# TensorE's order moved at five places of a hybrid pooling and recurrence block, one wait split, and the last three weight slabs loaded to another place

**Profile.** One profiled execution on the slowest core, in us unless ns is written; L12 is line 12 of the kernel. 1 busy time (PEld: TensorE's weight loads), 2 busy tenths in 40 slices (PEclk: granted clock), 3 DMA queues, 4 the chain that ended last, 5 costly groups with the idle time before them and its releaser, 6 DMA issues. The chain is left out here.

```text
span 301.8 us, 3867 instructions; the slowest of 8 cores (299.8 to 301.8 us)
## 1 busy us (share of the span) xinstructions
PE 293.2 (97%) x1538; PEld 249.6 (83%) x1538; DVE 199.7 (66%) x231; ACT 133.0 (44%) x159; POOL 1.3 (0%) x7
## 2 busy tenths in 40 slices
PE   7999999999999999999999999999999999999993
PEld 7788878888888888988888888878888889888872
DVE  0699779959997448467345767695566856524683
ACT  2999365231525524626545322434141440504562
POOL 0000000000000000001000000000000000000000
PEclk9999999999999999999999999999999999999999
DMA  6993571412045463475574321452441418342151
GB/s 150 321 331 115 193 199 63 138 71 72 0 114 180 144 189 141 118 227 153 136 244 125 115 91 69 151 178 55 156 130 79 135 76 269 113 175 72 62 147 70
DMA packets 12833, 42.00 MB, mean 139 GB/s; under 512 B 1552, under 2 KB 2832, under 8 KB 12816
## 3 DMA queue, kind: packets, MB, share of 16 engines
q1 hardware_dynamic: 12528, 41.24, 43.2%
q10 hardware_dynamic: 288, 0.52, 0.8%
HBM read 41.23 MB, written 0.52 MB: 138 GB/s over the span
## 5 line engine op out<-in xcount | busy, mean ns | idle before, releaser
L520 DVE TENSOR_TENSOR w_lo<-w_raw,w_hi 128x1024 fp32r<-128x1024 f32 x55 | 66.8, 1224 | 52.0 <-ACT w_hi L346 50.5
L346 ACT ACTIVATE w_hi<-w_raw 128x1024 fp32r<-128x1024 f32 x55 | 58.1, 1059 | 45.5 <-DMA w_raw<-w_units 11.3
L858 PE MATMUL BW<-v_hi,h_hi 128*128 128x512 f32 x128 | 51.9, 406 | 0.0
L858 PE MATMUL BW<-v_lo,h_hi 128*128 128x512 f32 x128 | 50.0, 391 | 0.0
L858 PE MATMUL BW<-v_hi,h_lo 128*128 128x512 f32 x128 | 49.9, 390 | 0.0
L399 ACT ACTIVATE v_pre<-BW,rin 128x512 f32<-128x512 f32 x14 | 9.6, 689 | 58.5 <-PE BW L858 58.4
L858 PEld LDWEIGHTS BW<-v_lo,h_hi 128*128 128x128 f32 x128 | 24.0, 188 | 5.3
L858 PEld LDWEIGHTS BW<-v_hi,h_lo 128*128 128x128 f32 x128 | 24.1, 189 | 4.3
L858 PEld LDWEIGHTS BW<-v_hi,h_hi 128*128 128x128 f32 x128 | 24.1, 188 | 4.2
L380 ACT ACTIVATE FS<-FS 128x1024 f32<-128x1024 f32 x8 | 8.5, 1062 | 19.4 <-DVE FS L571 19.3
L581 DVE TENSOR_TENSOR_SCAN FS<-FS,zero 128x896 f32<-128x896 f32 x8 | 16.2, 2020 | 0.3
(11 more groups left out here) (191 smaller groups left out, 528.4 us busy)
## 6 DMA issues: line engine op xcount, KB each, us to landing
w_raw<-w_units SPq DMA_DIRECT2D x63, 512.0 KB, 4.2
rinB<-gains SPq DMA_DIRECT2D x3, 512.0 KB, 5.8
w_raw<-w_first SPq DMA_DIRECT2D x7, 192.0 KB, 10.0
kT<-x_t SPq DMA_DIRECT2D x2, 512.0 KB, 8.2
v_own<-x_t SPq DMA_DIRECT2D x1, 512.0 KB, 10.3
S<-x_t SPq DMA_DIRECT2D x1, 512.0 KB, 10.0
Q<-x_t SPq DMA_DIRECT2D x1, 512.0 KB, 10.7
tok<-x_t SPq DMA_DIRECT2D x1, 512.0 KB, 11.7
```

What stands on the lines that cost most here:

```text
L346: act.activation(split_target(unit, w_hi, v_hi), raw(n), ACT.Copy).then_inc(hi_ready, 1)
L520: dve.tensor_tensor(split_target(unit, w_lo, v_lo), raw(n), split_target(unit, w_hi, v_hi).bitcast(f32), ALU.subtract).then_inc(lo_ready, 1)
L858: mm = pe.matmul(BW[:, t % 2 * HALF:(t % 2 + 1) * HALF], x[:, k, tile], w[:, cols], start=(k == 0 and i == 0), stop=(k == KT - 1 and i == ...
```

**Starting point.**

| what | value |
|---|---|
| time, median of 3 runs | 304.61 us (304.15 to 324.61) |
| time of the profiled execution | 303.62 us |
| span of the profiled execution, slowest core | 301.8 us (cores 299.8 to 301.8) |
| PE busy | 293.2 us, 97% |
| PE weight loads busy | 249.6 us, 83% |
| VectorE busy | 199.7 us, 66% |
| ScalarE busy | 133.0 us, 44% |
| DMA | 42.00 MB, mean 139 GB/s |
| granted clock, mean per core | 0.996 to 0.999 |

**Reference program.**

```python
D_MODEL = 1024; SEQ = 1024; BATCH = 1; DEPTH = 1; POOL_WINDOWS = (2, 4, 8, 16); HEAD_DIM = 128; CHUNK = 64

def causal_multiscale_pool(u, pool_w, pool_scale):
    ...                       # trailing mean over 2, 4, 8, 16 positions minus the token, one per group
    mixed = jnp.einsum('btgc,gcd->btgd', pooled - ug, pool_w)
    return mixed.reshape(B, T, D_POOL) * pool_scale

def hgrn2_chunked(q, k, v, log_f):
    # S_t = diag(f_t) S_{t-1} + k_t v_t^T, o_t = S_t^T q_t
    ...

def hybrid_layer(x, norm_g, w_in, pool_w, pool_scale, lb, rec_norm_g, w_out):
    h = rmsnorm(x, norm_g)
    proj = jnp.einsum('btd,de->bte', h, w_in)
    # pool_in, pool_gate, q, f_logit, i_in, rec_gate = six slices of 1024 columns
    ...
    y_pool = causal_multiscale_pool(pool_in, pool_w, pool_scale) * jax.nn.silu(pool_gate)
    f = lb + (1.0 - lb) * jax.nn.sigmoid(f_logit)
    rec = hgrn2_chunked(heads(jax.nn.silu(q)), heads(1.0 - f), heads(i_in), heads(jnp.log(f)))
    rec = rec * lax.rsqrt(jnp.mean(rec * rec, axis=-1, keepdims=True) + EPS)
    ...
    y_rec = rec.reshape(B, T, D_REC) * rec_norm_g * jax.nn.silu(rec_gate)
    y = jnp.concatenate([y_pool, y_rec], axis=-1)
    return x + jnp.einsum('bte,ed->btd', y, w_out)

# output: rmsnorm(hybrid_layer(...), final_norm_g)
```

**Patch.** Five places of TensorE's order move. Token piece 4 comes after the whole of tile V(1, 1) instead of ahead of its last part. Level 4 comes after own unit rg 5 instead of ahead of it. Output slab 6 goes from ahead of V(1, 7) to behind it, with "state(1, 6)" and the first norm moved into that tile. Slab 8 goes behind the second readout and its norm, and state(1, 7) between slabs 6 and 7. The transposes of the second readout come behind slabs 8, 9 and 10 in one piece. Head F 3 waits for one half of the broadcast norm (rinB) before its first matmul and for the other half before the first matmul of its second bank. The output units of the recurrent branch wait for the high part of y at their start and for the low part at their second product. The loads of the last three slabs (OUT[13] to OUT[15]) go to the place of the key tiles, each with a semaphore of its own, once all state steps are done, where before they waited for a raw place to be split.

```diff
--- before.py
+++ after.py
@@ -58,15 +58,15 @@
     + [("evac", 5), ("chain", 5), ("split", ("V", 1, 2)), ("F", 6, 0, 7), ("turn", 5), ("F", 6, 7, 8), ("evac", 6), ("chain", 6), ("split", ("V", 1, 3)),
        ("F", 7, 0, 7), ("turn", 6), ("F", 7, 7, 8),
        ("evac", 7), ("chain", 7), ("V", 1, 0, 0, 8)]
-    + own("pw", 0, 1) + [("pgain",), ("pwout",), ("V", 1, 1, 0, 2), ("turn", 7), ("keys",), ("V", 1, 1, 2, 7), ("tok", 4), ("V", 1, 1, 7, 8)]
+    + own("pw", 0, 1) + [("pgain",), ("pwout",), ("V", 1, 1, 0, 2), ("turn", 7), ("keys",), ("V", 1, 1, 2, 8), ("tok", 4)]
     + own("rg", 0, 1) + [("level", 0), ("state", 1, 1), ("V", 1, 2, 0, 4), ("level", 1), ("V", 1, 2, 4, 8), ("level", 2)]
-    + own("rg", 2, 3, 4) + [("state", 1, 2), ("tok", 5), ("V", 1, 3, 0, 4), ("level", 3), ("V", 1, 3, 4, 8), ("level", 4)]
-    + own("rg", 5, 6, 7) + [("rgout",), ("state", 1, 3), ("V", 1, 4, 0, 4), ("level", 5), ("V", 1, 4, 4, 8)]
+    + own("rg", 2, 3, 4) + [("state", 1, 2), ("tok", 5), ("V", 1, 3, 0, 4), ("level", 3), ("V", 1, 3, 4, 8)]
+    + own("rg", 5) + [("level", 4)] + own("rg", 6, 7) + [("rgout",), ("state", 1, 3), ("V", 1, 4, 0, 4), ("level", 5), ("V", 1, 4, 4, 8)]
     + out(0, 1, 2) + [("state", 1, 4), ("level", 6), ("V", 1, 5, 0, 4), ("level", 7), ("V", 1, 5, 4, 8)]
     + out(3, 4, 5) + [("state", 1, 5), ("level", 8), ("V", 1, 6, 0, 6), ("read", 0), ("V", 1, 6, 6, 8)]
-    + out(6) + [("state", 1, 6), ("rms", 0), ("V", 1, 7, 0, 6), ("yturn", 0), ("V", 1, 7, 6, 8)]
-    + [("seed", 0)] + out(7) + [("state", 1, 7), ("seed", 1)] + out(8) + [("read", 1), ("rms", 1)] + out(9, 10) + [("yturn", 1), ("split", OUT[13])]
-    + out(11, 12, 13) + [("res", 0)] + out(14, 15)
+    + [("rms", 0), ("V", 1, 7, 0, 4), ("state", 1, 6), ("V", 1, 7, 4, 6), ("yturn", 0), ("V", 1, 7, 6, 8), ("seed", 0)]
+    + out(6) + [("state", 1, 7)] + out(7) + [("seed", 1), ("split", OUT[10]), ("read", 1), ("rms", 1)] + out(8, 9, 10)
+    + [("yturn", 1), ("split", OUT[13])] + out(11, 12, 13) + [("res", 0)] + out(14, 15)
 )
 
 
@@ -105,6 +105,8 @@
 EARLY = [("F", 3), ("V", 0, 0), ("F", 4), ("V", 0, 1), ("V", 0, 2)]
 SPLITS = EARLY + [step[1] for step in STEPS if step[0] == "split"]
 SPLIT_AT = {unit: n for n, unit in enumerate(SPLITS)}
+LATE = SPLIT_AT[OUT[13]]
+assert SPLITS[LATE:] == OUT[13:]
 
 
 def build_program(nc, x_t, x_own, w_first0, w_first, w_units, gains, ident_in, masks_in, rcount_in, out_ap):
@@ -202,6 +204,7 @@
         x_half_loaded = sem("x_half_loaded")
         first_loaded = [sem(f"first_loaded{k}") for k in range(KT)]
         w_loaded = [sem(f"w_loaded{i}") for i in range(RAW)]
+        late_loaded = [sem(f"late_loaded{i}") for i in range(3)]
         gain_loaded = sem("gain_loaded")
         xres_loaded = sem("xres_loaded")
         out_stored = [sem(f"out_stored{h}") for h in range(2)]
@@ -235,6 +238,8 @@
 
         def raw(n):
 
+            if n >= LATE:
+                return kT_flat[:, (n - LATE) * KT * P:(n - LATE + 1) * KT * P]
             return w_raw[:, n % RAW * KT * P:(n % RAW + 1) * KT * P]
 
         def split_target(unit, ring, values):
@@ -285,6 +290,8 @@
             for n, unit in enumerate(SPLITS):
                 if n < RAW:
                     sp.wait_ge(flo_ready, (3, 6, 8)[n])
+                elif n >= LATE:
+                    sp.wait_ge(s_done, 2 * PT)
                 else:
                     sp.wait_ge(hi_ready, n - RAW + 1)
                     sp.wait_ge(lo_ready, n - RAW + 1)
@@ -303,7 +310,7 @@
                 if unit == OUT[6]:
                     sp.wait_ge(tok_turned, 6)
                     sp.dma_start(tok[:], x_own).then_inc(xres_loaded, 16)
-                sp.dma_start(raw(n), w_units[n]).then_inc(w_loaded[n % RAW], 16)
+                sp.dma_start(raw(n), w_units[n]).then_inc(late_loaded[n - LATE] if n >= LATE else w_loaded[n % RAW], 16)
             sp.wait_ge(fin_ready[1], 1)
             sp.dma_start(out_ap[:, HALF:D], og[:, HALF:D]).then_inc(out_stored[1], 16)
             for h in range(2):
@@ -335,7 +342,10 @@
 
             def split(unit):
                 n = SPLIT_AT[unit]
-                act.wait_ge(w_loaded[n % RAW], 16 * (n // RAW) + 16)
+                if n >= LATE:
+                    act.wait_ge(late_loaded[n - LATE], 16)
+                else:
+                    act.wait_ge(w_loaded[n % RAW], 16 * (n // RAW) + 16)
                 if unit[0] != "V":
                     if RING_AT[unit] >= RING:
                         act.wait_ge(unit_done, RING_AT[unit] - RING + 1)
@@ -822,7 +832,7 @@
                 if k0 == 0:
                     pe.wait_ge(hi_ready, n + 1)
                     if h == 3:
-                        pe.wait_ge(rinb_ready, 2)
+                        pe.wait_ge(rinb_ready, 1)
                     elif h == 6:
                         pe.wait_ge(v_kept, TT)
                     else:
@@ -833,6 +843,8 @@
                         if k == 0 and i == 2:
                             pe.wait_ge(lo_ready, n + 1)
                         for t in (0, HALF):
+                            if h == 3 and k == 0 and i == 0 and t:
+                                pe.wait_ge(rinb_ready, 2)
                             mm = pe.matmul(F_BANK[h][:, t:t + HALF], w[:, slot, cols], x[:, k, t:t + HALF],
                                            start=(k == 0 and i == 0), stop=(k == KT - 1 and i == 2), skip_group_check=True)
                 if k1 == KT:
@@ -913,13 +925,15 @@
                     if branch:
                         if pair == 0:
                             pe.wait_ge(seeded, half + 1)
-                        pe.wait_ge(ylo_ready, pair // 2 + 1)
+                        pe.wait_ge(yhi_ready, pair // 2 + 1)
                     elif half == 0 and pair == 0:
                         pe.wait_ge(yp_ready, 1)
                         pe.wait_ge(tok_lo, 4)
                     t_hi, t_lo = ((m_hi3, m_lo3), (y_hi, y_lo))[branch]
                     for i, (a, w) in enumerate(((t_hi, w_hi), (t_lo, w_hi), (t_hi, w_lo))):
-                        if i == 2:
+                        if i == 1 and branch:
+                            pe.wait_ge(ylo_ready, pair // 2 + 1)
+                        elif i == 2:
                             pe.wait_ge(lo_ready, n + 1)
                         for e in range(2):
                             mm = pe.matmul(OWN[:, cols], a[:, 2 * pair + e, :], w[:, slot, e * HALF:(e + 1) * HALF],
```

**Estimate beforehand.** The prediction took TensorE, busy for 97% of the span, as the bound. Five pauses summed to 1.3 us by listed waits, about 1.55 at most; with some 0.2 us possibly back, it expected 1.2 us less: 303.4 us, range 302.4 to 304.7.

**Outcome.** The kernel needs nearly the same time, 0.35% less.

The changed kernel takes 303.36 us (median of 11 executions) where the kernel before takes 304.17 us (median of its 11 executions in the same comparisons). The ratio of the two is 0.9965, with a 95% interval of 0.9954 to 0.9976. The medians differ by 0.81 us; by the ratio the gain is 1.06 us (0.73 to 1.40, the ends of the interval times 304.17). It is small but clear of the noise, and far inside 2%. In some executions a few cores had a lower granted clock and took longer, so the ratios are taken over the others, and the first series of experiments, in which cores 6 and 7 had a granted clock of 0.905 in nearly all executions, those of the kernel before too, is read from the spans of cores 0 to 3.

What follows compares the result with a forecast made beforehand.

Steps and rivals of the forecast that it cites:

- What bounds the kernel: Whole kernel: TensorE sets the time, busy for 97% of the span, so only short pauses can be won back.
- The pauses in the middle: Token piece 4, level 4 and head 3: by starts TensorE loses about 0.45, 0.29 and 0.3 us, nearly all winnable.
- the listed waits: TensorE's waits in the profile: 0.3 us at token piece 4 for VectorE's key copy, 0.2 at head 3 for the norm's broadcast.
- the sum with the listed values: All five TensorE pauses, token piece 4 and head 3 taken as listed: 1.3 us; by starts about 1.55 at most.
- The pauses in the tail: Second yturn and slab 12: TensorE loses 0.24 and 0.27 us, the latter for the low part of y; nearly all should go.
- What comes back: At slab 12: some 0.2 us pause may remain, as VectorE has two 1.2 us slab splits before the low part of y.
- only keeps pace: Last slabs: they load earlier, but TensorE did not wait for their split; this only matches a TensorE 1 us ahead.
- strongest way to the other side: Splits of slabs 10 to 15 bunch behind the second readout's norm; last three slabs wait about 1 us each: 306.5 us.

**Why the prediction was right, and where a step of it was off.**

The main cause of the measured gain is the three changes in the middle of the kernel, not the new tail. With token piece 4 and level 4 moved behind more matmuls and head 3's wait split by bank, and nothing else, the kernel took 302.72 us against 303.75 us, a ratio of 0.9965 (interval 0.9953 to 0.9977). That is the ratio of the whole change, 0.9965 (0.9954 to 0.9976). With the tail alone changed (the new order from slab 6 on, the wait for y by high and low part, and the new place of the last three slabs) the ratio was 1.0005 (0.9996 to 1.0014).

**What bounds the kernel.** The prediction said that TensorE sets the time, busy for 97% of the span, and that only its short pauses can be won. That held: the work stayed the same, and the matmuls of each core ended earlier by what TensorE waited less.

**The pauses in the middle.** The prediction read 0.45 us at token piece 4, 0.29 at level 4 and about 0.3 at head 3 from the distances between starts, about 1.05 us, where the list of waits gave 0.3 and 0.2 for two of them and nothing for level 4. With the three middle parts alone every one of the eight cores took 1.1 us less (254.8 where it had been 255.9 us, from the transposes of the first norm to the last matmul). In another trace of the same kernel five of six cores did so too, and the sixth won only 0.5 us, because its last two slabs landed in 4.5 and 4.3 us. The starts were right and the listed waits too short. The forecast, however, was taken nearer to the sum with the listed values, 1.3 us, than to the one by starts, 1.55.

**The pauses in the tail.** The prediction had 0.24 us at the second yturn and 0.27 us at slab 12. Both went, but a pause costs a little more than itself. Before, the pair of matmuls right behind the pause at slab 12 took 0.55 us from start to start where 0.46 is full pace, and the transposes of the second yturn took 0.41 us where they now take 0.36. With the tail alone changed, cores whose slab 12 landed early won 0.7 us.

**What comes back.** This is the step that was off, in its size and in its cause. The prediction gave back some 0.2 us at slab 12, because VectorE has two slab splits of 1.2 us ahead of the low part of y. The pause came there, but 0.26 to 0.70 us of it, on four of eight cores, and slab 14 was late too on two of them. With the last four slabs not loaded at all, and VectorE's order the same, the low part of y was ready 0.3 us early, no core had a pause and all took 254.1 us, so VectorE's order alone is not the cause. The cause is that slab 12's load lands late: 5.1 to 5.5 us after its issue on the four cores with the pause, 3.3 to 3.5 us on the four without. VectorE's order then passes the delay on, as the low part of y stands behind slab 12's.

**The new place of the last slabs.** The prediction said that it "only keeps pace" with an earlier TensorE. With the new order but the old raw places, the slowest of cores 0 to 3 spanned 301.77 us against 301.92 before, and TensorE waited for late slabs, 1.19 us at one of them. With the new order and without the new place nearly the whole gain is lost. But the new place also sets off three loads within 1.4 us of slab 12's. With the old places slab 12 landed in 3.1 to 3.7 us and its pause went. That these loads together slow slab 12's is shown to this extent: the late landing and the pause go with them.

The prediction's strongest way to the other side had waits of about 1 us for each of the last three slabs and 306.5 us. It did not come: on the slowest core slab 14 was late by 0.21 us. Waits of that size came only with the old places.

**Why half of the cores are hit.** This is less sure. In the changed kernel and with the tail alone it was one core of each pair (0 and 1, 2 and 3, and so on), the one that was later in its work, counted from its own first instruction, whose slab 12 was late:

```profile
282.00:284.00 2.00, 2.00 (x18) 1.91 (x17) 1.57 (x2) 1.33 (x2) 0.00 (x0) 1.00 0.00 0
284.00:286.00 2.00, 2.00 (x11) 1.64 (x10) 1.93 (x5) 1.25 (x3) 0.00 (x0) 1.00 0.89 270
286.00:288.00 2.00, 2.00 (x13) 1.68 (x12) 1.48 (x2) 0.93 (x2) 0.00 (x0) 1.00 1.05 190
```

```profile
282.00:284.00 2.00, 2.00 (x15) 1.79 (x14) 1.60 (x2) 0.93 (x2) 0.00 (x0) 1.00 0.80 246
284.00:286.00 2.00, 2.00 (x11) 1.65 (x10) 1.97 (x5) 1.46 (x3) 0.00 (x0) 1.00 1.02 414
286.00:288.00 2.00, 2.00 (x12) 1.69 (x11) 1.97 (x2) 1.33 (x2) 0.00 (x0) 1.00 1.10 285
```

These are windows of 2 us on core 3 and then on core 2 of the changed kernel (PE, PE weight loads, VectorE, ScalarE, GpSimd, granted clock, share of the DMA engines, GB/s). Slab 12's load was issued at 282.0 us on core 3 and at 281.4 on core 2. Core 2 moves 246 GB/s in the first window and 414 in the second, core 3 nothing and then 270 and 190. So the load is late before it moves anything: its first data moved 2.0 us after the issue on core 3 and 1.0 us after it on core 2. On all eight cores this was 2.0 to 2.6 us where slab 12 landed late and 0.9 to 1.1 us where it did not. It was 0.9 to 1.1 us on every core before, and with the new order and the old places too. This fits a pair of cores that share something on the way to memory, where the later core waits behind the four loads of the earlier one. But every time here is counted from a core's own first instruction, and no run took one core of a pair away, so it is argued and not shown.

The Trainium skill's HBM Reference, section Specifications (TRN2), says that two cores share one memory domain, with about 358 GB/s for each while both stream and about 425 for one alone. The 414 GB/s of core 2 lie between these two, and the 190 and 270 of core 3 below the share. Core 3 was late in starting, by the 2.0 us in which it moved nothing, as well as slower.

**Why the total was right all the same.** The prediction expected 1.2 us less, and 1.06 were measured by the ratio, 0.81 by the medians. That it named 303.4 us and 303.36 came is luck in part: it counted from 304.61, the median of three executions of the kernel before, whose median over 11 is 304.17. And two errors stood against each other. The pauses won are larger than in its sum: 1.8 us on the cores without late loads, where it had 1.3 us, at most 1.55. And what came back is larger than 0.2 us: 0.7 to 1.3 us on the four cores with late loads, among them the slowest one. The time follows the slowest core, and in each pair the core that is late at the start is also the one whose last slabs land late. So the tail's 0.7 us was won on cores that don't set the time. Of the parts of the tail only the new place was taken out by itself; what the order and the split wait for y are worth each is open.

**What to carry to other kernels.**

Read a pause of a busy engine from the distances between the starts of its instructions, against the full pace of the same form nearby: that gave 0.45 us where the wait list had 0.3, and found 0.29 us that it did not list. When a change starts several loads at the same moment near the end, look at every core for what lands late, and at the core that sets the time in particular; a gain on the fastest cores is none. Where several small changes come together, time each group by itself: here the three small moves in the middle carried all of the gain, and the new tail, larger in code, gave none.

**What the runs showed of the hardware.**

A 512 KB load that landed in 3.3 to 3.5 us on four cores took 5.1 to 5.5 us on the other four of the same execution, and each of these was the later core of its pair, with the same kernel and three more loads of the same size issued within 1.4 us behind it. Most of the difference is a late start: the first data moved 2.0 to 2.6 us after the issue on the late four and 0.9 to 1.1 us after it on the others. With the tail alone changed the load took 5.2 to 5.6 us against 3.2 to 3.4 us, again on one core of each pair. Before, with 2.3 us or more between the issues here, the last three loads took 3.1 to 4.1 us on every core.
